# A Fourier transform over tokens, folded once more

**Profile.** How to read it: one execution, slowest core, us unless ns; L and a number is a source line. 1 busy time by engine, 2 the same in 40 slices (tenths; PEclk the granted TensorE clock), 3 DMA queues, 4 the chain that set the end, 5 groups by cost and what they waited for, 6 DMA issues and landing times.

```text
span 959.8 us, 13630 instructions; the slowest of 8 cores (955.4 to 959.8 us)
## 1 busy us (share of the span) xinstructions
PE 928.0 (97%) x5376; PEld 791.5 (82%) x5376; DVE 569.3 (59%) x867; ACT 411.5 (43%) x713; POOL 256.9 (27%) x216
## 2 busy tenths in 40 slices
PE   6899999999998999999989999999999999999997
PEld 5899997888886777777768877888889779999996
DVE  5446474376758999999841169404775420555555
ACT  5324352122226777777830154413444321444434
POOL 3208514303423444444430507041100000000001
PEclk9899999999999999999999999999999998888888
DMA  8112202211242111311021435442215849977720
GB/s 263 65 51 89 87 3 69 106 44 27 83 121 72 22 23 23 111 23 23 7 80 52 122 131 158 141 156 66 81 52 169 271 163 325 336 268 268 264 88 22
DMA packets 38821, 108.63 MB, mean 113 GB/s; under 512 B 13847, under 2 KB 14259, under 8 KB 34919
## 3 DMA queue, kind: packets, MB, share of 16 engines
q1 hardware_dynamic: 31399, 86.58, 28.6%
q10 hardware_dynamic: 7184, 20.66, 6.2%
q0 software_dynamic: 176, 0.54, 0.2%
HBM read 96.71 MB, written 8.91 MB: 110 GB/s over the span
## 4 chain that ended last, share of the span: by engine, by line
PE 83%; DVE 7%; ACT 3%; DMA 3%; issue 2%; POOL 1%; ACTq 0%; DVEq 0%; POOLq 0%
PE psum L749 14%; PE psum L750 13%; PE psum L751 13%; PE psum L1327 10%; PE psum L1165 5%; PE psum L1017 3%; PE psum L1037 3%; PE psum L1056 3%; PE psum L1036 3%; PE psum L1058 3%; PE psum L1057 3%; PE psum L1313 2%; PE psum L1264 2%; DMA own_w<-weights_in 1%; DMA w_staging<-weights_split 1%
## 5 line engine op out<-in xcount | busy, mean ns | idle before, releaser
L1327 PEld LDWEIGHTS psum<-x_times_gain,own_w 128*128 128x128 f32 x704 | 97.3, 221 | 1.5
L1327 PE MATMUL psum<-x_times_gain,own_w 128*128 128x130 f32 x704 | 97.5, 307 | 0.0
L749 PE MATMUL psum<-u,w_ring 128*128 128x260 f32 (+1 forms) x256 | 89.8, 351 | 5.4 <-POOL w_ring L619 4.8
L619 POOL TENSOR_TENSOR w_ring<-w_staging,w_ring 128x1024 fp32r<-128x1024 f32 (+1 forms) x38 | 93.5, 2462 | 3.2
L2212 DVE TENSOR_REDUCE min_columns<-psum 128x1 fp32r<-128x1044 f32 x64 | 79.5, 1243 | 15.8 <-PE psum L1017 14.9
L616 POOL TENSOR_TENSOR w_ring<-w_staging,zero 128x8 fp32r<-128x8 f32 x38 | 11.6, 306 | 287.8 <-PE psum L751 206.6
L750 PE MATMUL psum<-u,w_ring 128*128 128x260 f32 (+1 forms) x256 | 88.0, 344 | 0.0
L751 PE MATMUL psum<-u,w_ring 128*128 128x260 f32 (+1 forms) x256 | 87.8, 343 | 0.0
L729 POOL TENSOR_TENSOR ffn_mid<-up_conv 128x128 f32<-128x128 f32 x21 | 9.6, 458 | 259.6 <-ACT up_conv L1894 155.2
L1655 ACT ACTIVATE probs_t_full<-psum 128x1024 f32<-128x1024 f32 x64 | 63.7, 1023 | 15.1 <-PE psum L1037 14.2
L2223 DVE TENSOR_TENSOR probs_t<-probs_t_full,probs_t 128x1024 fp32r<-128x1024 f32 x48 | 61.7, 1311 | 3.2 <-ACT probs_t_full L1655 2.6
(11 more groups left out here) (316 smaller groups left out, 2280.4 us busy)
## 6 DMA issues: line engine op xcount, KB each, us to landing
own_w<-weights_up SPq DMA_DIRECT2D x22, 1024.0 KB, 8.0
w_staging<-weights_split SPq DMA_DIRECT2D x33, 512.0 KB, 3.6
own_w<-weights_in SPq DMA_DIRECT2D x32, 512.0 KB, 4.8
own_w<-in_w_down SPq DMA_DIRECT2D x11, 1024.0 KB, 6.0
x_again<-in_x ACTq DMA_DIRECT2D x16, 256.0 KB, 2.8
scratch_x<-h ACTq DMA_DIRECT2D x8, 512.0 KB, 2.9
own_w<-weights_br SPq DMA_DIRECT2D x4, 1024.0 KB, 9.7
own_w<-weights_out SPq DMA_DIRECT2D x4, 1024.0 KB, 10.8
```

Source lines behind the costliest of these rows:

```text
L619: pool.tensor_tensor(lo[:, 0:width], WS[:, s, 0:width], plain(hi[:, 0:width]), ALU.subtract).then_inc(S["w_split"], 1)
L749: pe.matmul(dst, sh, mh, start=first, stop=False)
L1327: return pe.matmul(own_bank(m), OW[own_slot(CHUNK_OF["up", m // 2])][:, first:first + P], XG[:, k, :], start=k == 0, stop=k == KT - 1)
```

**Old kernel.**

| | before |
|---|---|
| median of 3 runs | 961.16 us (959.96 to 984.72) |
| profiled execution, its own time | 962.24 us |
| its span on the slowest core | 959.8 us (cores: 955.4 to 959.8) |
| PE busy | 928.0 us, 97% of the span, 5376 matmuls |
| PE weight loads, overlapping | 791.5 us, 82% |
| DVE / ACT / POOL busy | 569.3 / 411.5 / 256.9 us |
| chain that ended last, by engine | PE 83%, DVE 7%, ACT 3%, DMA 3%, issue 2%, POOL 1% |

**Task.**

```python
def fourier_branch(f_in, w_fmix, b_fmix):
    b, l, _ = f_in.shape                       # l = 1040: 16 meta tokens and 1024 tokens
    f = f_in.reshape(b, l, FOURIER_GROUPS, FOURIER_GROUP_DIM).astype(jnp.float32)
    fr = jnp.real(jnp.fft.fftn(f, axes=(1, 3), norm='ortho')).astype(f_in.dtype)
    out = jnp.einsum('blgc,gcd->blgd', fr, w_fmix) + b_fmix
    return out.reshape(b, l, FOURIER_WIDTH)
```

**Modification.** Frequencies are grouped by parity instead of by halves. For odd or for even frequencies alone, the cosine and the sine tables are symmetric or antisymmetric about the quarter of the period, so each of the two parts is folded once more: into 261 differences and 261 sums. A unit of the transform contracts two tiles of 128 rows and a rest (7 matmuls) where it contracted four and a rest (13). A fold takes seven VectorE operations where it took three, the DFT tables have half the size, the projection units of the last two column quarters go by feature tile, the units of the transform of the first half interleave cosine and sine, the last fold is turned ahead of the fourth unit, and GpSimd no longer waits for the second fold before it splits the DFT tables. The results of the two halves go to every second column of `f_out`.

```diff
-FOLDS = 521
+QUARTER = FOLD // 2
+FOLDS = 2 * (QUARTER + 1)
+DCH = 2 * HALF
-FIN = [...] + [(f, c) for c in (2, 3) for f in range(4)]
+FIN = [...] + [(f, c) for f in range(4) for c in (2, 3)]
+DFT_ORDER = [(0, 0), (0, 1), (1, 0), (1, 1), (0, 2), (1, 2), (0, 3), (1, 3)]
+LAST_FOLD_AT = 3
...
         def chunk_width(c):
-            return SLOT if C_DFT <= c < C_KV else WCH
+            return DCH if C_DFT <= c < C_KV else WCH
...
                 if c == C_FIN:
                     pool.wait_ge(S["v_chain"], REFINE * 3)
-                elif c == C_DFT:
-                    pool.wait_ge(S["fold_sum"], 6)
...
-            for n in range(8, 14):
+            for n in range(8, 16):
+                if n == 13:
+                    pe.wait_ge(S["rest_zero"], 1)
+                    pe.wait_ge(S["cw_done"], 2)
+                    turn_folded(0)
+                elif n == 15:
+                    turn_folded(1)
                 fin_unit(n)
-            pe.wait_ge(S["rest_zero"], 3)
-            pe.wait_ge(S["cw_done"], 2)
-            turn_folded(0)
-            fin_unit(14)
-            turn_folded(1)
-            fin_unit(15)
             turn_folded(2)
...
             for h in range(2):
+                for m, (kind, ct) in enumerate(DFT_ORDER):
+                    n, c = T_DFT + 16 * h + m, C_DFT + 2 * h + kind
+                    if h == 0 and m == LAST_FOLD_AT:
+                        turn_folded(3)
...
-                        for i in range(4):
-                            sh, sl = (FC[:, x, kind, i, P * ct:P * ct + P] for x in range(2))
+                    for i in range(2):
+                        sh, sl = (FC[:, x, kind, 2 * h + i, P * ct:P * ct + P] for x in range(2))
...
-                v.wait_ge(S["fi_free"], 13 + f)
+                v.wait_ge(S["fi_free"], 10 + 2 * f)
                 u, both = FRAW[:, f, :], FSUM[:, f % 2, :, :]
-                v.tensor_copy(both[:, 0, 0:FOLD + 1:FOLD], u[:, 0:FOLD + 1:FOLD]).then_inc(S["fold_sum"], 1)
-                v.tensor_tensor(both[:, 0, 1:FOLD], u[:, 1:FOLD], u[:, POS - 1:FOLD:-1], ALU.add).then_inc(S["fold_sum"], 1)
-                v.tensor_tensor(both[:, 1, 0:FOLD - 1], u[:, 1:FOLD], u[:, POS - 1:FOLD:-1],
-                                ALU.subtract).then_inc(S["fold_sum"], 1)
+                m = QUARTER + 1
+                mark(v.tensor_copy(FEVEN[:, 0:FOLD + 1:FOLD], u[:, 0:FOLD + 1:FOLD]))
+                link(v.tensor_tensor(FEVEN[:, 1:FOLD], u[:, 1:FOLD], u[:, POS - 1:FOLD:-1], ALU.add))
+                link(v.tensor_tensor(u[:, 1:FOLD], u[:, 1:FOLD], u[:, POS - 1:FOLD:-1], ALU.subtract))
+                for kind, (y, ops) in enumerate(((FEVEN, (ALU.subtract, ALU.add)), (u, (ALU.add, ALU.subtract)))):
+                    mark(v.tensor_tensor(both[:, kind, 0:m], y[:, 0:m], y[:, QUARTER:FOLD + 1][:, ::-1], ops[0]))
+                    v.tensor_tensor(both[:, kind, m:2 * m], y[:, 0:m][:, ::-1], y[:, QUARTER:FOLD + 1],
+                                    ops[1]).then_inc(S["fold_sum"], 1)
+                v.wait_ge(S["fold_sum"], 2 * f + 2)
...
                     if h == 0 and m == 2:
+                        v.wait_ge(S["ft_mm"], 12)
+                    elif h == 0 and m == LAST_FOLD_AT:
                         folded_lo(3)
```

More of the change, by code:

```diff
@@ L97 @@
 FIRST_TILES = [t for group in FIRST for t in group]
-FIN = [(0, 0), (1, 0), (2, 0), (0, 1), (1, 1), (2, 1), (3, 0), (3, 1)] + [(f, c) for c in (2, 3) for f in range(4)]
+FIN = [(0, 0), (1, 0), (2, 0), (0, 1), (1, 1), (2, 1), (3, 0), (3, 1)] + [(f, c) for f in range(4) for c in (2, 3)]
+FIN_MM = [sum(c < 3 for _, c in FIN[:n + 1]) for n in range(len(FIN))]
+DFT_ORDER = [(0, 0), (0, 1), (1, 0), (1, 1), (0, 2), (1, 2), (0, 3), (1, 3)]
+LAST_FOLD_AT = 3
 FIN_TILES = {2: (2, 3), 4: (4,), 5: (5,), 6: (6,), 7: (7,)}
@@ L194, in tm_signals @@
     for h in range(2):
-        groups += [(4, C_DFT + 2 * h + 1), (4, C_DFT + 2 * h + 2), (8, None)]
+        groups += [(7, C_DFT + 2 * h + 1), (1, C_DFT + 2 * h + 2), (8, None)]
     groups += [(KTILES, C_KV + 2), (TT, C_Q + 4), (TT, C_OUT + 4), (TT, C_OUT + 8), (TT, C_V2 + 4)]
@@ L278, in two_block_kernel @@
         FSUM = at("fold_sum", [P, 2, 2, FOLDS], R2 + 11296)
+        FEVEN = at("fold_even", [P, FOLD + 1], R2 + 19456)
         TAIL = at("dft_tail", [P, 4, HALF], R2 + 13384, F32R)
@@ L852, in turn_folded @@
                 for h in range(2):
-                    pe.wait_ge(S["fold_sum"], 3 * f + h + 2)
+                    pe.wait_ge(S["fold_sum"], 2 * f + h + 1)
                     for i in range(4):
-                        ins = pe.transpose(folded(h, i), FSUM[:, f % 2, h, P * i:P * i + P], IDENT[:, :])
+                        first = P * i + REST * (i >= 2)
+                        ins = pe.transpose(folded(h, i), FSUM[:, f % 2, h, first:first + P], IDENT[:, :])
                     ins.then_inc(S["ft_mm"], 1)
                 for h in range(2):
-                    ins = pe.transpose(folded(2, h)[0:REST, :], FSUM[:, f % 2, h, 4 * P:FOLDS], IDENT[:, :])
+                    ins = pe.transpose(folded(2, h)[0:REST, :], FSUM[:, f % 2, h, 2 * P:2 * P + REST], IDENT[:, :])
                 ins.then_inc(S["ft_mm"], 1)
@@ L900, in _ @@
             for h in range(2):
-                for kind in range(2):
-                    c = C_DFT + 2 * h + kind
-                    pe.wait_ge(S["w_split"], c + 1)
-                    mh, ml = slot(c)
[L905 to L913, removed]
-                        for i in range(4):
-                            sh, sl = (FC[:, x, kind, i, P * ct:P * ct + P] for x in range(2))
[L916 to L920, removed]
@@ new lines, in _ @@
+                for m, (kind, ct) in enumerate(DFT_ORDER):
+                    n, c = T_DFT + 16 * h + m, C_DFT + 2 * h + kind
+                    if h == 0 and m == LAST_FOLD_AT:
+                        turn_folded(3)
+                    if ct == 0:
+                        pe.wait_ge(S["w_split"], c + 1)
+                    if h == 0:
+                        pe.wait_ge(S["fc_lo"], 3 * ct + 3)
+                    if n >= 4:
+                        pe.wait_ge(S["tm_free"], n - 3)
+                    mh, ml = slot(c)
+                    dst = PB[:, tm_bank(n), 0:HALF]
+                    for i in range(2):
+                        sh, sl = (FC[:, x, kind, 2 * h + i, P * ct:P * ct + P] for x in range(2))
+                        vh, vl = (w[:, HALF * i:HALF * (i + 1)] for w in (mh, ml))
+                        three(dst, sh, sl, vh, vl, i == 0, False)
+                    ins = pe.matmul(dst, FCT[0:REST_ROWS, kind, P * ct:P * ct + P], TAIL[0:REST_ROWS, 2 * h + kind, :],
+                                    start=False, stop=True)
+                    ins.then_inc(S["w_used"] if ct == 3 else S["tm_mm"], 1)
@@ L1451, in fin_out @@
                 else:
-                    act.wait_ge(S["fi_mm"], n + 1)
+                    act.wait_ge(S["fi_mm"], FIN_MM[n])
                 act.activation(FRAW[:, f, HALF * c:HALF * (c + 1)], fin_bank(n), ACT.Copy).then_inc(S["fi_free"], 1)
@@ L1506, in _ @@
             for n in range(8, 16):
-                if n >= 14:
-                    folded_hi(n - 14)
+                if n in (13, 15):
+                    folded_hi(n // 2 - 6)
                 fin_out(n)
@@ L1516, in _ @@
                         ready(T_DFT + 15)
-                    if h == 0 and m == 2:
+                    kind, ct = DFT_ORDER[m]
+                    if h == 0 and m == LAST_FOLD_AT:
                         folded_hi(3)
                     ready(n)
-                    act.activation(DE[:, m // 4, 0, m % 4, :], PB[:, tm_bank(n), 0:HALF], ACT.Copy).then_inc(S["tm_hi"], 1)
+                    act.activation(DE[:, kind, 0, ct, :], PB[:, tm_bank(n), 0:HALF], ACT.Copy).then_inc(S["tm_hi"], 1)
                 for j in range(4):
@@ L2084, in _ @@
             v.wait_ge(S["v_chain"], chain[0])
-            for x in range(2):
-                v.memset(FSUM[:, x, 1, FOLD - 1:FOLDS], 0.0).then_inc(S["rest_zero"], 1)
             fold(0)
@@ L2097, in _ @@
                     n = T_DFT + 16 * h + m
+                    kind, ct = DFT_ORDER[m]
                     if h == 0 and m == 2:
+                        v.wait_ge(S["ft_mm"], 12)
+                    elif h == 0 and m == LAST_FOLD_AT:
                         folded_lo(3)
                     v.wait_ge(S["tm_hi"], 8 * h + m + 1)
[L2101 to L2105, removed]
+                    v.tensor_tensor(DE[:, kind, 1, ct, :], PB[:, tm_bank(n), 0:HALF],
+                                    plain(DE[:, kind, 0, ct, :]), ALU.subtract).then_inc(S["tm_free"], 1)
+                skip = META // 2 - h
+                drop = h
                 for j in range(4):
@@ L2109, in _ @@
                     v.wait_ge(S["ch_a"], 4 * h + j + 1)
-                    k0 = 1 + HALF * h
-                    v.tensor_tensor(FT1[:, j, k0 + skip - META:k0 + HALF - META], CHA[:, j % 2, skip:HALF],
```

(21 more changed lines are left out.)

**Effect.** New time over old: 0.9925, so faster.

The changed kernel takes 952.65 us (median of five runs, 951.4 to 955.15) against 961.1 us for the kernel before, measured beside it. The ratio is 0.9925, with a 95% interval of 0.9913 to 0.9938: 7.2 us less (6.0 to 8.4). The profiled execution took 951.47 us, with a span of 949.3 us on the slowest core; the mean of the eight cores' spans fell by 8.4 us, from 956.7 to 948.3.

What follows compares the result with a forecast made beforehand. The prediction took TensorE to bound the kernel where the change acts, busy 16.90 of 17.00 us from 100 to 117 us. Its sum was 961.2 - 11.9 (matmuls) + 2.5 (folds) = 951.8 us, range 947.5 to 957.5.

Steps and rivals of the forecast that it cites:

- 96 matmuls, 11.9 us, all on the path: Transform on TensorE: six of 13 matmuls leave each of 16 units, 96 x 0.124 = 11.9 us, all on the end-setting path.
- 2.5 us back at the folds, for the last fold alone: Folds ahead of the fourth transform unit: 1.6 us more per fold, only the last charged; TensorE waits 2 to 3 us more.
- The reason that the early folds cost so little: End of the projection: its new order lets the first two folds begin while TensorE still projects, so they are not charged.
- GpSimd's split of the tables may fall on the early folds, where the 2.5 us cover it: Early folds: GpSimd's split may run beside them; a two-column copy already takes 1.74 us beside it; the same allowance covers this.
- Emptying a unit's PSUM bank takes less than the next unit: Transform units: evacuation, 0.43 us on VectorE per unit, stays under a unit's 0.87 us.
- Later stages only start earlier, and TensorE leads them: Stages after the transform: they only start earlier, with TensorE leading them too; no time was charged.
- The strongest way to a slower time, a fall of the clock: Folds: waits lower TensorE's clock; the transform's remaining 20 us at half speed give about 970 us; over 2% slower: 0.02.

**Why the prediction came out as it did.**

The main cause is settled: the kernel is 7.2 us faster because 96 matmuls of the transform, at 0.124 us each, are gone from TensorE's path. With them put back alone, all else as changed, the stretch from the channel weights' matmul to the first turn of the keys takes 71.15 us, where it took 71.5 before the change and 63.0 with it, and the kernel took 960.05 and 960.88 us. In what follows the transform's stretch is the part of this up to the transform's last matmul.

- **96 matmuls, 11.9 us, all on the path.** Right. With the second folding left out the transform's stretch takes 47.7 us against 59.4 before: 11.7 us less.
- **2.5 us back at the folds, for the last fold alone.** Near in size: against the kernel with the second folding left out, the change costs 2.15 us in the median core, and TensorE's wait ahead of the last fold's turn is 2.6 to 3.0 us instead of 1.5. But the cores pay from 1.4 to 2.9 us, and not for the last fold alone: on three cores TensorE also waited 0.2 to 0.5 us for the first, and on two its clock fell. That the median comes near 2.5 is in part luck. The reason that the early folds cost so little holds: with the projection's old order the same stretch takes 5.25 us more, with a new wait of 2.9 us at the first fold and two falls of TensorE's clock.
- **GpSimd's split of the tables may fall on the early folds, where the 2.5 us cover it.** Half right. A split did fall on the first fold (one of its added operations took 1.53 us instead of 0.42, core 5). What the prediction did not see is the last table's split: it becomes possible when the last projection unit is done, which is also when the last fold begins, and the fold's subtraction takes 1.68 us instead of 0.70. With that split held back until the folds are done, the transform's stretch is 1.5 us shorter. These 1.5 us are not a part of the 2.15: with the second folding left out the last subtraction was held up just so, 1.80 us. What both give together was not tried.
- **Emptying a unit's PSUM bank takes less than the next unit.** Right: with units of 0.84 us VectorE still waited 4.4 us in all for ScalarE between its 16 subtractions.
- **Later stages only start earlier, and TensorE leads them.** This step failed. TensorE came sooner, but GpSimd did not: the interleaved order frees both table slots only at the end of the second half, two of its splits, 3.7 us each, then lie ahead of the memsets with which it prepares the tile of the values, and the first turn of k comes 1.05 us later behind the transform than before. With the second half back in its old order this stretch takes 12.1 us again, instead of 13.15.
- **The strongest way to a slower time, a fall of the clock.** It does exist, but small: two of eight cores ran at the lower level for some microseconds behind the last fold's wait. Their transform took 1.4 to 1.5 us longer than that of the two cores that waited as long and kept the clock; the prediction put the loss at nearly 20 us.

The sum, then: 11.9 less 0.2, 2.15 and 1.05 is 8.5 us, and the mean core's span fell by 8.4 from one profiled execution to the other. The forecast was 9.4; the 1.05 us that the later stages lost stand in none of its terms. The measured time goes by the slowest core, which gained 7.2 us (6.0 to 8.4). The 1.2 us between the two are mostly a matter of which executions are compared: over all undisturbed ones on record, four of the changed kernel and nine of the kernel before, on more than one chip, the mean core's span went from 956.3 to 948.9 us, 7.4 us less, and the profiled execution of the changed kernel is the shortest of its four. What made the other three some 0.8 us longer was not profiled.

**What to carry to other kernels.**

Work taken off the busiest engine comes back in full where nothing else is close behind it; look for what was hidden behind that work, here the last fold, and for slower engines that must wait for a slot to come free and no longer have the time to catch up, here GpSimd. Reordering units changes when their buffers come free, so give each part of a program only the reordering that it needs. When a wait has been moved, look in the trace for what the freed engine now runs beside, before you book the gain.

**What the runs showed of the hardware.**

VectorE and GpSimd held each other up for whole instructions. With the memsets of the values put early, a two-column operation of VectorE that takes 0.15 us alone took 2.36 us and ended with GpSimd's 2.39 us subtraction; in the changed kernel the fold's subtraction that began 0.56 us after GpSimd's took 1.68 us instead of 0.70. The one that came second lost: GpSimd's own subtraction, which began while VectorE's addition was running, took 1.69 us where it takes 1.32 elsewhere. The fold's copy of two columns, which has one input, was held up as well: beside that split it took 0.43 us instead of 0.17. An operation of VectorE that takes one of its inputs from PSUM was not held up; here one of 0.42 us runs inside GpSimd's 2.43 us (changed kernel, core 5):

```profile
104.85 0.42 DVE L2121 TENSOR_TENSOR f_out<-channel_a,psum 128x253 f32<-128x253 f32 x1
```

```profile
104.46 2.43 POOL L625 TENSOR_TENSOR w_ring<-w_staging,w_ring 128x1024 fp32r<-128x1024 f32 x1
```

The Trainium skill states this in "SBUF — State Buffer", section "Who interferes with whom": a VectorE instruction with two SBUF inputs contends with a GpSimd instruction that reads SBUF, whoever issues first holds the shared ports for the whole instruction, and one with at most one SBUF input does not contend unless it runs in one of VectorE's two-port modes, which a copy can enter. By that rule, the trace agrees, with the numbers above; in which mode the copy ran no run here shows.

TensorE's clock reacted to waits in some executions and not in others. Of the eight cores of the changed kernel, which waited 2.6 to 3.0 us for the last fold in an otherwise busy stretch, two (waits of 3.0 and 2.9 us) went on partly at 1.2 GHz (granted clock 0.50), and six kept 2.4 GHz, two of them after waits as long; with the last table's split held back and waits of 1.3 to 1.7 us none fell. What tells the cores apart was not tried.
